# Projection chunks that alternate between two sets of four PSUM banks, each with its own evacuation counter

### What does this kernel compute?

```python
h = rms_norm(x, g_mix)
u = h @ w_in                       # 1024 x 7168
q, k, v, g_ret, glu_a, glu_b, m_ret, m_conv = split(u)
ret = group_norm(retention_chunkwise(rotary(q), rotary(k), v))
y_ret = (silu(g_ret) * ret) @ w_ret_out
c = causal_depthwise_conv(glu_a * sigmoid(glu_b), w_dw) + b_dw     # 31 taps
y_conv = silu(layer_norm(c)) @ w_conv_out + b_conv_out
x = x + (sigmoid(m_ret) * y_ret + sigmoid(m_conv) * y_conv) @ w_o
x = x + moe(rms_norm(x))           # top 4 of 32 experts
x = x + sigmoid(rms_norm(x) @ w_ple_gate) * (p @ w_ple_proj)
return rms_norm(x)
```

### Which lines change?

Each chunk gets a set of banks: 0 to 3 (set 0) or 4 to 7 (set 1). Chunks 0 to 9 alternate, 10 to 15 all use set 0, and 16 to 19 use 1, 0, 1, 0. Each set has an evacuation counter, and SET_TURN[c] is the number of earlier chunks on the set of c. So a chunk's first matmuls wait for the last chunk on the same set. The transposes of q and k for the retention, which write banks 4 and 5 after granule 0 of chunk 10, now wait until all four banks of chunk 9 are evacuated. On TensorE the loop over chunks 1 to 3 is unrolled, and the one over 4 to 9 has two chunks in its body.

```diff
+BANK_SET = [c % 2 for c in range(CH_MC)] + [0] * (CH_YC - CH_MC) + [1, 0, 1, 0]
+SET_TURN = [sum(BANK_SET[i] == BANK_SET[c] for i in range(c)) for c in range(CHUNKS)]
...
-        bank_free = sem("bank_free")
+        bank_free = [sem("bank_free_a"), sem("bank_free_b")]
...
+        def chunk_bank(c, b):
+            return bank[4 * BANK_SET[c] + b]
+
+        def wait_evacuated(engine, c, n):
+            engine.wait_ge(bank_free[BANK_SET[c]], 4 * SET_TURN[c] + n)
...
-        def pe_chunk(pe, c, hi, lo, stationary, ready=None, after=None):
+        def pe_chunk(pe, c, hi, lo, stationary, ready=None, after=None, which=None, before=None):
+            which = BANK_SET[c] if which is None else which
+            before = 4 * SET_TURN[c] if before is None else before
...
-                        if kt == 0 and (not isinstance(c, int) or c > 0):
-                            pe.wait_ge(bank_free, 4 * (c - 1) + b + 1)
+                        if kt == 0 and not (isinstance(before, int) and before == 0):
+                            pe.wait_ge(bank_free[which], before - 3 + b)
...
-                            mm = nc.tensor.matmul(bank[b][:], a, m, start=(kt == 0 and i == 0),
+                            mm = nc.tensor.matmul(bank[4 * which + b][:], a, m, start=(kt == 0 and i == 0),
...
-            with pe.Fori(1, CH_QK) as c:
+            for c in range(1, CH_QK):
                 pe_chunk(pe, c, h_hi, h_lo, True)
 
-            with pe.Fori(CH_QK, CH_MC) as c:
-                pe_chunk(pe, c, h_hi, h_lo, False)
+            with pe.Fori(0, (CH_MC - CH_QK) // 2) as j:
+                pe_chunk(pe, 2 * j + CH_QK, h_hi, h_lo, False, which=0, before=4 * j + 4 * SET_TURN[CH_QK])
+                pe_chunk(pe, 2 * j + CH_QK + 1, h_hi, h_lo, False, which=1, before=4 * j + 4 * SET_TURN[CH_QK + 1])
...
+                    wait_evacuated(pe, CH_MC - 1, 4)
...
-            pe.wait_ge(bank_free, 4 * CHUNKS)
+            wait_evacuated(pe, CHUNKS - 1, 4)
...
-                        if 4 * (c - 8) + b >= 2:
-                            act.wait_ge(bank_free, 4 * c + b - 1)
+                        if b >= 2:
+                            wait_evacuated(act, c, b - 1)
+                        elif c == 9:
+                            wait_evacuated(act, c - 1, b + 3)
...
-                        V.tensor_tensor(g[:, b, (c - 8) * NCOL:(c - 7) * NCOL], bank[b][:], gs[b % 2][:],
-                                        ALU.mult).then_inc(bank_free, 1)
+                        V.tensor_tensor(g[:, b, (c - 8) * NCOL:(c - 7) * NCOL], chunk_bank(c, b)[:], gs[b % 2][:],
+                                        ALU.mult).then_inc(freed, 1)
...
```

More of the change, by code:

```diff
@@ L867, in turned_hi_part, with sigmoid_tile @@
                                      scale=col(first, ct)).then_inc(turned_hi, 1)
-            def sigmoid_tile(c, b, out, done=bank_free):
+            def sigmoid_tile(c, b, out, done=None):
                 act.wait_ge(bank_done, 4 * c + b + 1)
-                nc.scalar.activation(out, bank[b][:], ACT.Sigmoid).then_inc(done, 1)
+                done = bank_free[BANK_SET[c]] if done is None else done
+                nc.scalar.activation(out, chunk_bank(c, b)[:], ACT.Sigmoid).then_inc(done, 1)
             def k_turned(j):
@@ L879, in evac @@
                     if c:
-                        act.wait_ge(bank_free, 4 * c)
+                        wait_evacuated(act, c - 1, 4)
                     for b in range(2):
@@ L886, in evac @@
                         nc.scalar.copy((q, k)[c - 4][:, b].rearrange("p h a r -> p (h a r)"),
-                                       bank[b][:]).then_inc(bank_free, 1)
+                                       chunk_bank(c, b)[:]).then_inc(bank_free[BANK_SET[c]], 1)
                 elif c in (6, 7):
@@ L890, in evac @@
                         act.wait_ge(bank_done, 4 * c + b + 1)
-                        nc.scalar.copy(v[:, b, (c - 6) * NCOL:(c - 5) * NCOL], bank[b][:]).then_inc(bank_free, 1)
+                        nc.scalar.copy(v[:, b, (c - 6) * NCOL:(c - 5) * NCOL],
+                                       chunk_bank(c, b)[:]).then_inc(bank_free[BANK_SET[c]], 1)
                 elif c in (8, 9):
@@ L961, in _ @@
                                      scale=col(PR_FFN, ct)).then_inc(turned_out, 1)
-            root_mean_squares(0, lambda tt: act.wait_ge(bank_free, 4 * (CHUNKS - 1) + tt + 1), lambda tt: xn2[:, tt, :])
+            root_mean_squares(0, lambda tt: wait_evacuated(act, CHUNKS - 1, tt + 1), lambda tt: xn2[:, tt, :])
             def embedded(tiles):
@@ L1282, in evac @@
             def evac(c):
+                freed = bank_free[BANK_SET[c]]
                 if c in (0, 1, 2, 3):
-                    dve.wait_ge(bank_free, 4 * c + 2)
+                    wait_evacuated(dve, c, 2)
                     for b in (2, 3):
                         dve.wait_ge(bank_done, 4 * c + b + 1)
-                        V.tensor_tensor(cin[:, 2 * c + b - 2, TAPS - 1:], bank[b][:], sgb[:, b - 2, :],
-                                        ALU.mult).then_inc(bank_free, 1)
-                    dve.wait_ge(bank_free, 4 * c + 4)
+                        V.tensor_tensor(cin[:, 2 * c + b - 2, TAPS - 1:], chunk_bank(c, b)[:], sgb[:, b - 2, :],
+                                        ALU.mult).then_inc(freed, 1)
+                    wait_evacuated(dve, c, 4)
                     dve.sem_inc(cin_done, 2)
@@ L1301, in evac @@
                         done()
-                        V.tensor_tensor(sm_r[:, i, :], bank[b][:], sm_r[:, i, :], ALU.mult).then_inc(bank_free, 1)
+                        V.tensor_tensor(sm_r[:, i, :], chunk_bank(c, b)[:], sm_r[:, i, :],
+                                        ALU.mult).then_inc(freed, 1)
                     elif c in (16, 17):
@@ L1305, in evac @@
                         done()
-                        V.scalar_tensor_tensor(sm_c[:, i, :], bank[b][:], col(PR_BCO, i), sm_c[:, i, :],
-                                               ALU.add, ALU.mult).then_inc(bank_free, 1)
+                        V.scalar_tensor_tensor(sm_c[:, i, :], chunk_bank(c, b)[:], col(PR_BCO, i), sm_c[:, i, :],
+                                               ALU.add, ALU.mult).then_inc(freed, 1)
                     elif c in (18, 19):
@@ L1310, in evac @@
                         xs = x[:, b, (c - 18) * NCOL:(c - 17) * NCOL]
-                        V.tensor_tensor(xs, bank[b][:], xs, ALU.add).then_inc(bank_free, 1)
+                        V.tensor_tensor(xs, chunk_bank(c, b)[:], xs, ALU.add).then_inc(freed, 1)
                 if c in (16, 17):
@@ L1314, in evac @@
                     for i in tiles:
-                        dve.wait_ge(bank_free, 4 * 16 + i + 1)
+                        wait_evacuated(dve, c, i - 4 * (c - 16) + 1)
                         V.tensor_tensor(sm_c[:, i, :], sm_c[:, i, :], sm_r[:, i, :], ALU.add).then_inc(mix_ready, 1)
@@ L1384, in _ @@
                             dve.wait_ge(q_ready, TT)
-                            dve.wait_ge(bank_free, 4 * CH_V)
+                            wait_evacuated(dve, CH_V - 1, 4)
                         rotate(V, own, k, 2, s, rot_a, rot_b, k_ready)
```

### What did one profiled run look like?

One profiled execution on the slowest core, in us unless ns is written; L12 is line 12 of the kernel. 1 busy time (PEld: TensorE's weight loads), 2 busy tenths in 40 slices (PEclk: granted clock), 3 DMA queues, 4 the chain that ended last, 5 costly groups with the idle time before them and its releaser, 6 DMA issues. The chain is left out here.

```text
span 1843.2 us, 22454 instructions
## 1 busy us (share of the span) xinstructions
PE 1743.5 (95%) x7801; PEld 1283.5 (70%) x7801; DVE 1526.2 (83%) x1242; ACT 1060.1 (58%) x808; POOL 185.9 (10%) x183
## 2 busy tenths in 40 slices
PE   6989979999997999999999999999999999999877
PEld 5768857886774677777777777777777777777546
DVE  3779987876434899999999999999999999999665
ACT  4212222236216577777777777777777777777434
POOL 1000000000002011111111111111111111111000
PEclk9999989999998899999999999999999999999969
DMA  5223322222264699999999999999999999999551
GB/s 160 81 79 91 93 78 58 69 80 69 92 259 173 255 362 376 363 375 366 367 379 374 367 358 374 371 366 374 365 372 363 380 362 365 372 365 346 193 201 46
DMA packets 110723, 485.58 MB, mean 263 GB/s; under 512 B 11496, under 2 KB 20672, under 8 KB 77344
## 3 DMA queue, kind: packets, MB, share of 16 engines
q1 hardware_dynamic: 102304, 464.89, 67.6%
q0 software_dynamic: 8320, 20.23, 3.5%
q10 hardware_dynamic: 64, 0.02, 0.0%
HBM read 477.10 MB, written 16.78 MB: 268 GB/s over the span
## 5 line engine op out<-in xcount | busy, mean ns | idle before, releaser
L1504 DVE TENSOR_TENSOR lo<-wslot,hi 128x2048 fp32r<-128x2048 f32 x256 | 574.5, 2283 | 23.9 <-ACT hi L997 23.9
L997 ACT CAST hi<-wslot 128x2048 fp32r<-128x2048 f32 x256 | 489.4, 1913 | 166.3 <-PE banks L721 114.4
L1509 DVE TENSOR_TENSOR lo<-wslot,hi 128x2048 fp32r<-128x2048 f32 x128 | 293.0, 2289 | 46.2 <-ACT hi L1006 46.2
L1006 ACT CAST hi<-wslot 128x2048 fp32r<-128x2048 f32 x128 | 245.2, 1915 | 112.8 <-PE banks L721 79.4
L862 ACT CAST whi<-raw 128x1024 fp32r<-128x1024 f32 x80 | 83.8, 1051 | 301.5 <-DMA raw<-in_w_in 230.7
L721 PE MATMUL banks<-hi,xT_hi 128*96 128x512 f32 x896 | 244.7, 395 | 0.1
L721 PE MATMUL banks<-lo,xT_hi 128*96 128x512 f32 x896 | 244.3, 394 | 0.0
L721 PE MATMUL banks<-hi,xT_lo 128*96 128x512 f32 x896 | 243.5, 393 | 0.0
L1239 DVE TENSOR_TENSOR wlo<-raw,whi 128x1024 fp32r<-128x1024 f32 x80 | 97.6, 1224 | 118.3 <-ACT whi L862 117.4
L721 PEld LDWEIGHTS banks<-hi,xT_hi 128*96 128x96 f32 x896 | 145.6, 163 | 63.2 <-DVE lo L1504 0.9
L721 PEld LDWEIGHTS banks<-lo,xT_hi 128*96 128x96 f32 x896 | 145.8, 163 | 62.5
(11 more groups left out here) (242 smaller groups left out, 2370.9 us busy)
## 6 DMA issues: line engine op xcount, KB each, us to landing
wslot<-in_w_gu SPq DMA_DIRECT2D x256, 1024.0 KB, 6.8
wslot<-in_w_down SPq DMA_DIRECT2D x128, 1024.0 KB, 7.4
raw<-in_w_in SPq DMA_DIRECT2D x40, 512.0 KB, 3.8
raw<-in_w_in SPq DMA_DIRECT2D x32, 256.0 KB, 3.1
yb<-y_rows SPq DMA_DIRECT2D x4, 2048.0 KB, 10.9
raw<-in_w_ret_out SPq DMA_DIRECT2D x8, 512.0 KB, 3.7
raw<-in_w_conv_out SPq DMA_DIRECT2D x8, 512.0 KB, 3.7
raw<-in_w_o SPq DMA_DIRECT2D x8, 512.0 KB, 3.8
```

Source lines behind the costliest of these rows:

```text
L997: nc.scalar.copy(hi[s % 4][:], wslot[s][:]).then_inc(gu_hi, 1)
L1006: nc.scalar.copy(hi[r][:], wslot[GU_SLOTS + r][:]).then_inc(dn_hi, 1)
L1504: V.tensor_tensor(lo[s][:], wslot[s][:], hi[s % 4][:].bitcast(F32), ALU.subtract).then_inc(gu_lo, 1)
L1509: V.tensor_tensor(lo[GU_SLOTS + r][:], wslot[GU_SLOTS + r][:], hi[r][:].bitcast(F32), ALU.subtract).then_inc(dn_lo, 1)
```

### How long did it take before?

| what | value |
| --- | --- |
| median of 3 runs | 1842.99 us (1840.74 to 1847.2) |
| the profiled execution's own time | 1844.96 us |
| its span in the profile | 1843.2 us |
| granted TensorE clock, mean over the span | 0.973 |
| PE busy | 1743.5 us (95%) |
| DVE busy | 1526.2 us (83%) |
| ACT busy | 1060.1 us (58%) |

### What was expected?

TensorE was taken to set the pace in the mixing stage, with VectorE's late evacuations holding it at chunk boundaries. Waits of 10.7 + 9 + 5.3 + 3.4 + 1.5 = 30 us plus 5 us clock gave 1843 - 35 = 1808 us, range 1796 to 1824.

### Did it help?

Change in run time: -2.6%.

The changed kernel took 1796.28 us, the median of 4 runs (1791.3 to 1796.76), against 1844.77 us (1840.74 to 1847.2) for the kernel before beside it: a ratio of 0.9735, 95% interval 0.9717 to 0.9752, 48.5 us less. In a second comparison it took 1794.6 us against 1845.18 us, ratio 0.9729 (0.971 to 0.9748). The profiled execution has a span of 1794.2 us and a granted clock of 0.978; before, 1843.2 us and 0.973.

A forecast was written before the change was run, and what follows sets the result against it.

The forecast's parts named there:

- The waits: Mixing stage: TensorE's waits for banks at chunk boundaries, less a new wait, claimed to give 30 us.
- the three waits on the GLU's evacuation: Mixing stage, chunk boundaries: TensorE's three waits for cin removed, 10.7 us.
- those on the gate, the merge and the residual evacuations: Mixing stage: waits for sm_r and sm_c removed, 7.2 us; of the waits for g, 5.3 and 3.4 us go.
- a new wait of 5.4 us inside chunk 10: The 8.8 us wait ahead of chunk 10 becomes one for all of chunk 9 after one granule; 3.4 us go.
- The 1.5 us: Before chunk 10's weights: chunk 9's earlier start takes in 1.5 us of VectorE's 7.68 us idle.
- the short waits: Mixing stage: shorter TensorE waits, besides those for cin, sm_r, sm_c and g, removed for some 2 us.
- The other side of the forecast: Mixing stage: VectorE sets the pace, waits only move, chunk 10's new wait delays retention by 5 us; 1849 us; slower 0.02.
- The clock term: Mixing stage: the granted clock, lower in stretches with waits, should give back about 5 us.

### Why the direction was right and the size too small

The forecast was faster by 35 us, to 1808 us; measured were 48.5 us less, 1796.28 us, at the low edge of its range of 1796 to 1824 us, and by the ratio on the 1842.99 us that it started from (0.9735 x 1842.99 = 1794.2 us) below it.

**The main cause** is that chunks no longer wait for the banks of the chunk before, with the clock that each long wait cost on top. With every chunk put back on one set of banks, and all else of the change left in, the waits came back one for one and the mixing stage ended at 549.8 us, as before the change (550.6 us); with two sets it ends at 505.3 us. Counted from its first chunk the stage takes 44.3 us less with two sets than with one, of the 49.0 us by which the two spans differ.

**The waits came out right in their sum.** The forecast took the three waits on the GLU's evacuation (10.7 us), those on the gate, the merge and the residual evacuations, and set against them a new wait of 5.4 us inside chunk 10, shortened by 1.5 us as chunk 9 starts earlier, for 30 us in all. The traces: the waits ahead of chunks 1, 2 to 4, 6, 9, 10 and 16 to 19 sum to 35.0 us before and are gone, and the new one is 5.41 us, which makes 29.6 us. The 1.5 us were not gained, as VectorE's idle time went but the new wait was not shortened by it; the short waits, taken as some 2 us, were 3.0 us. That these two nearly cancel is luck. The other side of the forecast, that VectorE sets the pace and the waits only move, for 1849 us, did not happen: at 22.5 to 23.8 us busy of 25 VectorE let TensorE do nine chunks in a row at 21.76 us each.

**The clock term was mis-sized**, and this is the first of three steps that failed: 5 us were forecast. In the kernel before with its waits filled by matmuls that nobody reads, the granted clock stayed at 1.00 in the whole stage and the stage took 11.5 us less, of which 0.9 us are two short waits of that one trace that no fill touches. The changed kernel pays 2.2 us of this back behind its new wait (chunk 10 takes 37.20 - 5.41 = 31.8 us in it, 29.55 us in the kernel with filled waits, and the granted clock of 250 to 275 us is 0.87; in a second trace of the changed kernel it is 1.4 us and 0.93). The net is 9.3 us, or 8.4 us without the two short waits, well over the forecast. It could have been read before: chunk 2 took 27.45 us with a wait of 3.70 us in it, which leaves 23.75 us for work that chunk 6 did in 22.1 us. The forecast looked at the mean clock of stretches instead of taking the chunks apart. The Trainium skill's page "TensorE: Matmul & The Clock Gate", in "What's actually happening", says that "the default state is throttled, and activity releases the throttle"; the traces agree, with matmuls 0.42 to 0.47 us apart behind a wait of 3.67 us and 0.227 us apart where TensorE never stops.

**A small cost of each hand-over was left out**, the second step that failed. Also where hardly a wait is listed, a chunk between others on the same banks took 22.0 to 22.1 us (chunks 5 to 8, less the waits behind them), against 21.76 us on alternating banks: the first matmul on banks just evacuated comes 0.35 to 0.57 us after the one before it instead of 0.23 us, and the next few are slower by 0.1 us together. With the earlier start of chunk 0 (0.9 us), waits and clock make 29.6 + 9.3 + 0.9 = 39.8 us of the stage's 45.3 us, and 5.5 us are left. 14 chunks now start on the other set than the chunk before (1 to 10 and 16 to 19), so the hand-overs come to 14 x 0.3 = 4.2 us, an estimate from chunks 5 to 8; the remaining 1.3 us aren't located.

**The loops were not costed at all**, the third step that failed. The forecast named no effect of unrolling. With the form of TensorE's two loops changed and nothing else, the kernel was 6.5 us faster (ratio 0.9965, 0.9953 to 0.9977); with all chunks on one set but the rest of the change in, 4.0 us (0.9972). Nothing of it is in the stage with the loops. TensorE's idle time in issue ahead of a group of transposes 1200 us behind the stage, on the path that ended last, was 8.7 us in the one trace of the kernel before and 5.5 to 6.0 us in seven traces of kernels with an unrolled loop. Why is open: that it is where the instructions lie in the program is a guess that these runs don't test.

So of the 14.0 us by which the difference of the spans, 49.0 us, exceeds the forecast of 35 us, 4.3 us are clock, 5.5 us hand-overs and what isn't located, and 0.9 us the earlier start, less 0.4 us of waits, all in the stage; the other 3.7 us lie behind it, where the form of the loops alone was worth 4.0 and 6.5 us.

### What carries over to other kernels?

When TensorE waits for an evacuation at each change of tile and banks are free, alternate between two sets with a counter for each; the evacuation may then be a whole tile late. Price such a wait by the whole tile against an undisturbed one, start to start, and not by the wait alone: here waits of 3.3 to 3.7 us cost 5.7 us each. The Trainium skill's page "TensorE: Matmul & The Clock Gate", in "HAM oscillation — how this bites in real kernels", tells of a kernel, limited by its waits for DMA and then restructured, in which double-buffering PSUM gave no further gain; here it gave 44 us, as the evacuation stood on the path of 11 of 19 chunk changes, so the listed waits of TensorE decide, not the habit.

### What did the runs show of the hardware that was not expected?

- Six waits of 3.3 to 8.8 us of TensorE cost 1.6 to 2.7 us each beyond themselves, against chunks of 22.05 us (the one ahead of chunk 10, 2.3 us against the kernel with filled waits), most of it in work at half rate. A longer wait didn't cost more: 4.12 us cost 2.7 us, and 5.33 us cost 1.6 us. Nor is the price fixed: behind the wait ahead of chunk 9, 5.3 to 5.6 us in four kernels, the matmuls at half rate cost 1.4, 1.4, 1.8 and 2.6 us. Waits of 1.5 to 1.7 us (ahead of chunks 17 to 19) cost only themselves: chunks 17 and 18 took 22.06 and 22.05 us without the waits behind them.
- Matmuls that do nothing can make a kernel faster: 139 of them in the waits took the kernel from 1840.17 to 1825.4 us, of which some 10.6 us are clock.
- With the form of two of TensorE's loops changed, an idle time in issue some 1500 us behind them in the program was 3 us shorter (8.7 us in one trace, 5.5 to 6.0 us in seven).
- The first matmul of a chunk on banks just evacuated starts 0.12 to 0.34 us late (chunks 5 to 8), where the listed wait is 0.17 us or none; on a second set of banks it doesn't (0.227 us, as between any two).
